# Scaling x instead of the hidden tiles, a new order of two products, and fewer accumulating transfers in a SwiGLU kernel

### Which function is being tuned?

```python
def _rmsnorm(x, g):
    xf = x.astype(jnp.float32)
    y = xf * lax.rsqrt(jnp.mean(jnp.square(xf), axis=-1, keepdims=True) + EPS)
    return (y * g.astype(jnp.float32)).astype(x.dtype)

def _half_ffn(x, norm_g, w_gate, w_up, w_down):
    h = _rmsnorm(x, norm_g)
    return x + 0.5 * ((jax.nn.silu(h @ w_gate) * (h @ w_up)) @ w_down)
...
        xp = _half_ffn(xp, ffn1_norm[l], ffn1_w_gate[l], ffn1_w_up[l], ffn1_w_down[l])
        ...
        xp = xp + mixed @ w_out[l]
        xp = _half_ffn(xp, ffn2_norm[l], ffn2_w_gate[l], ffn2_w_up[l], ffn2_w_down[l])
```

### What does the change do?

Write h for the normalised input. Before, a hidden tile was silu(gate) x up x rstd. Now hidden tiles go without that last rstd; x is multiplied by 1/rstd (`make_std`, `x_to_std`) before the first down part is added to it, and by rstd again after the last (`add_down`, `last_down`). `make_hid` writes to the place where the tile is used; the first two tiles of a part are kept in `hid2`, and for the spread parts ScalarE copies them later (`move_tile`). P5 is run before P2 in every unit, and the load waits follow. The accumulating transfer remains in the spread units and in gate tiles 8 to 17 of each stage; in the other 19 gate units VectorE adds both blocks in one operation within `weight_sums`.

```diff
+def sum_by_transfer(s, v):
+    return strassen(s, v) and strassen(s, v - 1) and strassen(s, v - 2) and not (PLAN[s][v][0] == "gate" and not FIRST[1] + AHEAD < PLAN[s][v][1] < FIRST[3] + AHEAD)
...
             sp.dma_start(full[:, r, 1:5:3, 0:w], src[:, 2:3, :].to_broadcast([P, 2, w])).then_inc(c_loaded[r], 16)
+            if strassen(s, v - 3):
+                sp.wait_ge(products, product_no(s, v - 3, "P2"))
             sp.dma_start(full[:, r, 0:4:3, 0:w], src[:, 0:2, :]).then_inc(a_loaded[r], 16)
...
+                p5(s, v)
                 p2(s, v)
-                p5(s, v)
...
         def hi_a(s, v):
-            act.wait_ge(g_added[v % 3], k)
+            if sum_by_transfer(s, v):
+                act.wait_ge(g_added[v % 3], 16 * (transfer_sums(s, v) + 1))
+            else:
+                act.wait_ge(added, first_sums(s, v) + 1)
...
+        def move_tile(s, f):
+            n, t = STAGES[s]["n"], f - FIRST[part_of(f)]
+            act.wait_ge(hid_made, hids(s, f))
+            part_read(act, s, part_of(f) - 1)
+            nc.scalar.copy(hfull7[:, 0, t * 2 * n:(t + 1) * 2 * n], tile_of(s, f)).then_inc(hmoved, 1)
...
         def weight_sums(s, v):
-            dve.wait_ge(g_added[r], k)
+            if sum_by_transfer(s, v):
+                dve.wait_ge(g_added[r], 16 * (transfer_sums(s, v) + 1))
+            else:
+                dve.wait_ge(c_loaded[r], k)
+                nc.vector.tensor_tensor(full[:, r, 1:5:3, 0:w], full[:, r, 1:5:3, 0:w], full[:, r, 0:7:6, 0:w], ALU.add
+                                        ).then_inc(added, 1)
+                dve.wait_ge(added, first_sums(s, v) + 1)
...
         def make_hid(s, v):
-            nc.vector.tensor_tensor(hid2[:, f % 2, cols], upn[:, cols], gate[:, cols], ALU.mult).then_inc(hid_made, 1)
+            nc.vector.tensor_tensor(tile_of(s, f), upn[:, cols], gate[:, cols], ALU.mult).then_inc(hid_made, 1)
...
-        def scale_tile(s, f):
...
-            nc.vector.tensor_tensor(dst, hid2[:, f % 2, cols], rstd[:, cols], ALU.mult).then_inc(hscaled, 1)
+        def x_to_std(s, d):
...
+            nc.vector.tensor_tensor(xT[:, d, cols], xT[:, d, cols], std[:, cols], ALU.mult).then_inc(x_in_std, 1)
...
         def add_down(s, p, d):
...
+            add = nc.vector.scalar_tensor_tensor(out=halves(dst, n), in0=pair[d % 2][:, :, 0:n], scalar=-0.5,
+                                                 in1=halves(x_d, n), op0=ALU.mult, op1=ALU.add)
+            if p == 0:
+                add.then_inc(x_added, 1)
+                return
+            add.then_inc(x_summed, 1)
+            dve.wait_ge(x_summed, KD * s + d + 1)
+            nc.vector.tensor_tensor(dst, dst, rstd[:, cols], ALU.mult).then_inc(x_added, 1)
...
         def units(s):
...
+                    if p == 0:
+                        x_to_std(s, 2 * q)
+                        x_to_std(s, 2 * q + 1)
                     for d in (2 * q, 2 * q + 1):
...
         def add_blocks(s):
             for v, unit in enumerate(PLAN[s]):
-                if not strassen(s, v):
+                if not sum_by_transfer(s, v):
                     continue
```

More of the change, by code:

```diff
@@ L156, in numbers @@
             elif strassen(s, v - 1):
-                names = [("P1", v), ("P7", v), ("P3", v - 1), ("P6", v), ("P4", v - 1), ("P2", v), ("P5", v)]
+                names = [("P1", v), ("P7", v), ("P3", v - 1), ("P6", v), ("P4", v - 1), ("P5", v), ("P2", v)]
             else:
-                names = [("P1", v), ("P7", v), ("P6", v), ("P2", v), ("P5", v)]
+                names = [("P1", v), ("P7", v), ("P6", v), ("P5", v), ("P2", v)]
             for name, w in names:
@@ L177, in slot_uses, with transfer_sums, first_sums, ahead @@
     return sum(strassen(t, w) and w % 3 == v % 3 for t in range(s + 1) for w in range(len(PLAN[t]) if t < s else v))
+def sum_by_transfer(s, v):
+    return strassen(s, v) and strassen(s, v - 1) and strassen(s, v - 2) and not (PLAN[s][v][0] == "gate" and not FIRST[1] + AHEAD < PLAN[s][v][1] < FIRST[3] + AHEAD)
+def transfer_sums(s, v):
+    return sum(sum_by_transfer(t, w) and w % 3 == v % 3
+               for t in range(s + 1) for w in range(len(PLAN[t]) if t < s else v))
+def first_sums(s, v):
+    return sum(strassen(t, w) and not sum_by_transfer(t, w)
+               for t in range(s + 1) for w in range(len(PLAN[t]) if t < s else v))
+def ahead(f):
+    return f in [FIRST[p] + i for p in (1, 2, 3) for i in range(AHEAD)]
+def hids(s, f):
+    return (KF - PLAIN[0]) * s + f - PLAIN[s] + 1
 def whole_unit(s, p, d):
@@ L282, in build @@
     sqsum, o_t4 = place("sqsum", [P, NT], offset=max(m_end, hfull_end))
+    std, _ = place("std", [P, NT], offset=max(m_end, hfull_end))
     t4, o_sq = place("t4", [P, KC, NH_ALL], offset=o_t4)
@@ L383, in build @@
     hhi_ready = sem("hhi_ready")
-    hscaled = sem("hscaled")
+    hmoved = sem("hmoved")
+    std_made = sem("std_made")
+    x_in_std = sem("x_in_std")
+    x_summed = sem("x_summed")
     hsums_made = sem("hsums_made")
@@ L436, in build @@
     g_added = [sem(f"g_added{r}") for r in range(3)]
+    added = sem("added")
     products = sem("products")
@@ L556, in pair_no, with tile_of, part_read @@
         return 2 * PAIRS * s + PAIRS * (part_of(f) - 1) + (f - FIRST[part_of(f)]) // 2
+    def tile_of(s, f):
+        n, c0, p = STAGES[s]["n"], STAGES[s]["c0"], part_of(f)
+        t = f - FIRST[p]
+        if ahead(f):
+            return hid2[:, t, c0:c0 + 2 * n]
+        return hfull7[:, t // 2, (t % 2) * 2 * n:(t % 2 + 1) * 2 * n] if SPREAD[p] else hfull[:, t, c0:c0 + 2 * n]
+    def part_read(engine, s, p):
+        if SPREAD[p]:
+            last = PLAN[s].index(("spread", p, 3))
+            engine.wait_ge(products, product_no(s, last, "P4"))
+        else:
+            engine.wait_ge(unit_done, whole_unit(s, p, KD - 1) + 1)
     block = ctx.enter_context(nc.Block())
@@ L1283, in hi_a @@
         def hi_a(s, v):
-            k, w = 16 * (slot_uses(s, v) + 1), width(s, v)
-            act.wait_ge(a_loaded[v % 3], k)
-            act.wait_ge(g_added[v % 3], k)
+            w = width(s, v)
+            act.wait_ge(a_loaded[v % 3], 16 * (slot_uses(s, v) + 1))
+            if sum_by_transfer(s, v):
+                act.wait_ge(g_added[v % 3], 16 * (transfer_sums(s, v) + 1))
+            else:
+                act.wait_ge(added, first_sums(s, v) + 1)
             hi_slot_free(s, v, "P7")
@@ L1351, in tile_hi @@
             n, c0, t = STAGES[s]["n"], STAGES[s]["c0"], f - FIRST[part_of(f)]
-            act.wait_ge(hscaled, KF * s + f + 1)
-            nc.scalar.copy(hhi[:, t, c0:c0 + 2 * n], hfull[:, t, c0:c0 + 2 * n]).then_inc(hhi_ready, 1)
+            if f < PLAIN[s]:
+                act.wait_ge(evacuated, STAGES[s]["ea"] + 2 * f + 2)
+            else:
+                act.wait_ge(hid_made, hids(s, f))
+            if ahead(f):
+                part_read(act, s, part_of(f) - 1)
+            nc.scalar.copy(hhi[:, t, c0:c0 + 2 * n], tile_of(s, f)).then_inc(hhi_ready, 1)
+        def move_tile(s, f):
+            n, t = STAGES[s]["n"], f - FIRST[part_of(f)]
+            act.wait_ge(hid_made, hids(s, f))
+            part_read(act, s, part_of(f) - 1)
+            nc.scalar.copy(hfull7[:, 0, t * 2 * n:(t + 1) * 2 * n], tile_of(s, f)).then_inc(hmoved, 1)
         def pair_hi(s, f):
@@ L1425, in units @@
                     silu_0(s, v)
+                if unit[0] == "gate" and unit[1] in (FIRST[1] + 2, FIRST[2] + 2):
+                    move_tile(s, unit[1] - 2)
+                    move_tile(s, unit[1] - 1)
                 tiles_hi(s, v)
@@ L1798, in make_hid @@
             u, c0, n, f = unit_no(s, v), STAGES[s]["c0"], STAGES[s]["n"], PLAN[s][v][1]
-            cols = slice(c0, c0 + 2 * n)
+            cols, p = slice(c0, c0 + 2 * n), part_of(f)
+            if p and f == FIRST[p] + AHEAD:
+                part_read(dve, s, p - 1)
             dve.wait_ge(silu0_ready, gates[s][v] + 1)
@@ L1814, in add_odd, with make_std @@
                                            ).then_inc(x_added, 3)
-        def scale_tile(s, f):
[L1818 to L1830, removed]
-            nc.vector.tensor_tensor(dst, hid2[:, f % 2, cols], rstd[:, cols], ALU.mult).then_inc(hscaled, 1)
+        def x_to_std(s, d):
+            n, c0 = STAGES[s]["n"], STAGES[s]["c0"]
+            cols = slice(c0, c0 + 2 * n)
+            dve.wait_ge(std_made, s + 1)
+            nc.vector.tensor_tensor(xT[:, d, cols], xT[:, d, cols], std[:, cols], ALU.mult).then_inc(x_in_std, 1)
+        def make_std(s):
+            n, c0 = STAGES[s]["n"], STAGES[s]["c0"]
+            cols = slice(c0, c0 + 2 * n)
+            nc.vector.reciprocal(std[:, cols], rstd[:, cols]).then_inc(std_made, 1)
         def pair_sums(s, f):
@@ L1836, in pair_sums @@
             t = hfull7[:, k, 0:7 * n].rearrange("p (b n) -> p b n", n=n)
-            dve.wait_ge(hscaled, KF * s + f + 1)
+            if k == 0:
+                dve.wait_ge(hmoved, 2 * (2 * s + part_of(f)))
+            else:
```

(27 more changed lines are left out.)

### What does the profiler show before the change?

One profiled execution on the slowest core, in us unless ns is written; L12 is line 12 of the kernel. 1 busy time (PEld: TensorE's weight loads), 2 busy tenths in 40 slices (PEclk: granted clock), 3 DMA queues, 4 the chain that ended last, 5 costly groups with the idle time before them and its releaser, 6 DMA issues.

```text
span 897.3 us, 17078 instructions
## 1 busy us (share of the span) xinstructions
PE 868.3 (97%) x6943; PEld 851.1 (95%) x6943; DVE 680.0 (76%) x1047; ACT 433.5 (48%) x694; POOL 98.8 (11%) x92
## 2 busy tenths in 40 slices
PE   9999899999999997999999999998999999999888
PEld 8999899999999997999888999998999999999888
DVE  7975499889998973645886797854998889889732
ACT  8642265545555542434753565522655455546410
POOL 0000111111111100012422001001111111111000
PEclk9999999999999997999999999998999999999989
DMA  8332866677667821522312618528666786677231
GB/s 303 81 107 71 235 157 164 152 193 217 154 139 203 199 72 41 185 86 69 113 50 62 176 28 220 130 71 229 164 163 149 197 217 158 145 203 188 72 95 71
DMA packets 64973, 128.46 MB, mean 143 GB/s; under 512 B 5472, under 2 KB 20960, under 8 KB 64896
## 3 DMA queue, kind: packets, MB, share of 16 engines
q1 hardware_dynamic: 48208, 98.16, 33.1%
q0 software_dynamic: 14960, 26.74, 19.4%
q10 hardware_dynamic: 1728, 2.48, 0.8%
HBM read 123.42 MB, written 3.60 MB: 142 GB/s over the span
## 4 chain that ended last, share of the span: by engine, by line
PE 81%; DVE 7%; DMA 7%; issue 3%; ACT 2%; SPq 0%; DVEq 0%; ACTq 0%
PE ps L707 17%; PE ps L828 16%; PE ps L830 16%; PE ps L829 16%; PE ps L910 11%; DMA full<-gu 6%; DVE wlo L1732 2%; PE ps L1079 1%; PE ps L1061 1%; ACT whi L1310 1%; PE ps L1070 1%; DVE hlo L1852 1%; DVE hfull L1831 1%; DMA xT<-x 1%; DVE hid L1804 1%
## 5 line engine op out<-in xcount | busy, mean ns | idle before, releaser
L828 PE MATMUL ps<-xhi,whi 128*128 128x260 f32 (+1 forms) x1092 | 314.0, 288 | 14.7 <-ACT u4c L1334 5.4
L830 PE MATMUL ps<-xhi,wlo 128*128 128x260 f32 (+1 forms) x1092 | 312.3, 286 | 0.0
L829 PE MATMUL ps<-xlo,whi 128*128 128x260 f32 (+1 forms) x1092 | 312.1, 286 | 0.0
L828 PEld LDWEIGHTS ps<-xhi,whi 128*128 128x128 f32 x1092 | 207.9, 190 | 17.6 <-DVE wlo L1732 7.6
L1732 DVE TENSOR_TENSOR wlo<-full,whi 128x1024 fp32r<-128x1024 f32 (+1 forms) x165 | 210.6, 1304 | 0.0
L830 PEld LDWEIGHTS ps<-xhi,wlo 128*128 128x128 f32 x1092 | 208.1, 191 | 0.0
L829 PEld LDWEIGHTS ps<-xlo,whi 128*128 128x128 f32 x1092 | 208.0, 191 | 0.0
L829 PE MATMUL ps<-hlo,whi 128*128 128x268 f32 (+1 forms) x336 | 95.6, 285 | 0.0
L828 PE MATMUL ps<-hhi,whi 128*128 128x268 f32 (+1 forms) x336 | 95.5, 284 | 0.1
L2317 POOL DMA_DIRECT2D full<-gu x39 | 47.0, 1206 | 440.6 <-DMA full<-gu 440.6
L830 PE MATMUL ps<-hhi,wlo 128*128 128x268 f32 (+1 forms) x336 | 95.4, 284 | 0.0
(11 more groups left out here) (212 smaller groups left out, 1510.4 us busy)
## 6 DMA issues: line engine op xcount, KB each, us to landing
full<-gu SPq DMA_DIRECT2D x78, 512.0 KB, 4.9
full<-gu POOLq DMA_DIRECT2D x39, 512.0 KB, 6.1
full<-d SPq DMA_DIRECT2D x32, 384.0 KB, 3.8
full<-gu SPq DMA_DIRECT2D x39, 256.0 KB, 4.7
full<-d POOLq DMA_DIRECT2D x16, 384.0 KB, 5.3
full<-d SPq DMA_DIRECT2D x8, 768.0 KB, 4.2
raw<-w_in SPq DMA_DIRECT2D x10, 512.0 KB, 3.8
raw<-gu SPq DMA_DIRECT2D x8, 512.0 KB, 5.1
```

The lines of the kernel that those rows point to most:

```text
L828: nc.tensor.matmul(dst, whi_t, mhi_t, start=(first and pr == 0), stop=False, skip_group_check=True)
L829: nc.tensor.matmul(dst, whi_t, mlo_t, start=False, stop=False, skip_group_check=True)
L830: last = nc.tensor.matmul(dst, wlo_t, mhi_t, start=False, stop=(pr == pairs - 1), skip_group_check=True)
```

### What were the times without the change?

| | |
|---|---|
| time, median of 2 runs | 900.07 us (898.44 to 901.7) |
| the profiled execution: time, span | 899.08 us, 897.3 us |
| busy TensorE matmul (PE), VectorE (DVE), ScalarE (ACT) | 868.3, 680.0, 433.5 us |
| share of the span, PE, DVE, ACT | 97%, 76%, 48% |
| chain that ended last: PE, DVE, DMA, issue, ACT | 81%, 7%, 7%, 3%, 2% |
| mean granted TensorE clock of the span | 0.985 |

### Faster or slower?

Change in run time: +3.8%.

| | before | after |
|---|---|---|
| time, median | 898.56 us (10 runs, 896.49 to 901.7) | 934.26 us (11 runs, 927.32 to 937.43) |
| profiled execution, span | 897.3 us | 930.7 us |
| busy TensorE, VectorE, ScalarE | 868.3, 680.0, 433.5 us | 869.5, 702.4, 435.5 us |
| share of the span | 97%, 76%, 48% | 93%, 75%, 47% |
| weight loads (PEld) busy | 851.1 us (95%) | 847.6 us (91%) |

The ratio is 1.0379, with a 95% interval of 1.0351 to 1.0407: slower by about 34 us. TensorE does the same 6,943 matmuls in nearly the same busy time (868.3 and 869.5 us); of the 33.4 us by which the span grew, 32.2 us are holes. VectorE's share fell a little although it does 22 us more.

A forecast was written before the change was run, and what follows sets the result against it. With TensorE 97% busy, only its holes were taken to pay; -8.5 - 1.4 - 0.5 + 0.4 = -10 us gave 890 us, range 882 to 899 with 8 in 10.

The forecast's parts named there:

- the one clause on the order: Gate units behind the first down part: P5 ahead of P2 needs that a product sooner, so two thirds back, 8.5 us.
- the loss before: Gate units behind each stage's first down part: TensorE idles 4.20 + 3.04 + 0.39 us, lower clocks cost about 1.75 + 2.0 + 1.5 us.
- The rival: Units 18 to 21 and stage 1's first: VectorE nearly full, half the gain goes, about 904 us; no chance of its own.
- The removed accumulations: Gate units behind the first down part: VectorE additions of 1.22 us replace transfers, wait falls by 7 us or so.
- The sum of the rest: Whole kernel: -8.5 - 1.4 - 0.5 + 0.4 = -10 us.
- The largest term: Gate units behind both first down parts: 8.5 us back, two thirds of 12.9 us.
- The multiplication at the end: Last half of y: one more multiplication, costing about 0.4 us.
- the shorter way into the last down part: Chain into the last down part: dropping `scale_tile` takes away 0.73 us, twice, 1.4 us.

### Why was the prediction wrong?

Forecast: 890 us, likely within 2%. Measured: 934.26 us, 3.8% slower.

**The main cause is running P5 ahead of P2.** With P2 put back ahead of P5 and everything else of the change kept, the kernel took 894.97 us (0.9944 of before); with that order alone put into the kernel before, it took 933.71 us (1.0364). The order costs 1.0379 / 0.9944, about 39 us; the rest of the change, by itself, brings about 5 us.

**The step that failed** was the one clause on the order. The forecast took the gate units behind the first down part of each stage, where it put the loss before at 12.9 us; it counted on two thirds of that back, and not all, because P5 needs its input "a product sooner". Its sum priced the order nowhere else. Two things are wrong in it. First, the swap takes two products of cover, not one. VectorE's row of operations begins with `take_single`, which takes the result of P2. ScalarE's `keep_u2`, the copy of P6's result that P5 waits for, stands in ScalarE's program behind operations that wait for the end of that row. Between P2 and the next unit's P5 TensorE had P5, P1, P7, P3, P6, P4 and P2 to do: 84 matmuls, about 10.3 us at 0.123 us from one to the next. With P2 last and P5 first only five are left: 60 matmuls, 7.4 us. P5 moved up and P2 moved down, and both count. From `take_single` to the end of `keep_u2` it takes 8.3 us, measured with either order, in a unit in which VectorE also sums and splits a pair of hidden tiles: it fits in 10.3 us and not in 7.4 us. Second, this isn't the price of a transition but of about half of the 55 seven-product units: P5 waits 28 times, 1.25 us on average, 35.1 us in all, against 2.9 us before. It waits where the row is long, in 12 units with a pair (every second one of tiles 7 to 17) and in 15 units whose row has an addition in it; in a unit without either the row took 6.3 us, and P5 waited for nothing.

**What hid it.** The dependence of P5 on VectorE is in no data: u2c comes straight from P6. It is in ScalarE's program order, where the copy stands behind `silu_1` (the SiLU of half a gate tile) and `hi_a` (the next unit's weights rounded), which wait for VectorE. Moving the copy ahead of both, with P5 still first, brought the time from 934.26 to 905.97 us.

The Trainium skill, Perfetto Trace Analysis, Optimization Strategy, says that the same gap repeating on the engine that should be saturated can mean too little SBUF or PSUM for the next tile. No buffer was changed when the copy was moved, and the waits for it fell from 35.1 to 2.2 us; here the gap came from program order. About 11 us over the kernel with the old order stayed; whether the order or the move holds them isn't shown.

**The rival was right in direction and in part in cause.** The strongest way to the slower side was given as 904 us, by additions on a nearly full VectorE with P5's earlier need beside them. The two do meet: 17.1 of the 35.1 us stand in units whose row has an addition, and the additions cost about 10 us in the new order (with all transfers put back the kernel took 923.8 us). But the loss doesn't need them: with all transfers back the kernel was still 2.7% slower than before, and with the old order the kernel that has all additions is faster than before. Nor was VectorE full: from 300 to 325 us, among tiles 18 to 21, it was busy 21.74 of 25 us, and over the span its share fell from 76 to 75% while it waited 41.0 us for P2.

**The removed accumulations: right in mechanism, too large in size.** The transfers of 9.00 and 8.43 us left the chain and the clock of those windows, between 0.92 and 0.94 before, rose to 1.00, as foreseen. The sum of the rest was put at 10 us; the change without its new order brought 5 us. The largest term, 8.5 us at the two first down parts, can be estimated by counts of matmuls in that kernel: 572 against 554 from 50 to 125 us, 782 against 777 from 550 to 650 us, 23 more at 0.123 us, about 2.8 us. Left out of the sum was the reciprocal that makes 1/rstd: 3.49 and 3.39 us of VectorE in the second gate unit of each stage, in stage 0 right ahead of the first down part. With the old order TensorE has two waits right behind it:

```profile
79.07 0.40 PE L878 MATMUL ps<-xhi,whi 128*128 128x268 f32 x1 [1.22 <-DVE upn L1831]
563.60 0.39 PE L878 MATMUL ps<-xhi,whi 128*128 128x260 f32 x1 [1.22 <-DVE wlo L1806]
```

The reciprocals start at 75.23 and 558.13, the operations waited for stand behind them in VectorE's program, and the kernel before has no wait at either place. That is 2.4 us of the missing part; the rest stays open, and no run has the change without the reciprocal.

**The multiplication at the end** and the shorter way into the last down part are too small to be told apart from these runs: TensorE's two waits for the hidden tile's low part there take 5.5 us together in place of 7.3 us, near the 1.4 us counted on.

### What carries over to other kernels?

Before two operations of the busiest engine are exchanged, follow the loop from the one that moves back, through every engine's program order, to the one that moves up: both shifts come off the same slack, and a loop that repeats per unit is paid per unit. Look for it where the trace shows no waits at all; a row of 8.3 us under 10.3 us of cover leaves no mark until the cover shrinks. Take the longest row among the units, and not a typical one: here 6.3 us still fitted and 8.3 us did not. Ask of an instruction not only what data it needs but what stands ahead of it in its engine's queue.

### What did the hardware show that was not expected?

A reciprocal on VectorE takes about five times a multiplication of the same width. The two lines of the kernel after (ns min/median/max, starts, forms):

```profile
L1897 DVE TENSOR_TENSOR xT<-xT,std x16: 690/702/712, 84.5 to 640.8; 128x536 f32<-128x536 f32 x8, 128x520 f32<-128x520 f32 x8
L1903 DVE RECIPROCAL std<-rstd x2: 3394/3444/3493, 76.5 to 578.2; 128x536 f32<-128x536 f32 x1, 128x520 f32<-128x520 f32 x1
```

The Trainium skill, VectorE: DVE Perf Modes, section "First, the fixed hardware budget", has the reciprocal as an iterative divide with a repeat count of 8. The measured ratio, 3444 / 702, is 4.9.

And many short holes mostly left the clock alone: with a wait of 1 to 2 us in every second unit the granted clock stayed at 1.00, the 2.4 GHz level, in the windows of the pair tiles above, and the mean of the span rose from 0.985 to 0.992 although the kernel was slower. Not everywhere: in two windows of stage 1's gate tiles, around waits of 2.12 and 1.71 us for `keep_u2`, 14 us apart, it was lower:

```profile
725.00:750.00 25.00, 22.88 (x186) 22.70 (x185) 19.02 (x28) 10.52 (x15) 3.60 (x3) 0.97 0.88 222
750.00:775.00 25.00, 22.76 (x180) 22.38 (x180) 18.89 (x27) 12.70 (x19) 2.41 (x2) 0.96 0.64 151
```
